# Recurrence of a linear-attention block: scores of all chunks first, in 32-column pieces, and the order of the next head's products

## The chip, the cores and the metric

The kernel runs on one core of a Trainium2 chip. The metric is the device time of one execution in microseconds. Names of engines: PE is TensorE, ACT is ScalarE, DVE is VectorE, POOL is GpSimd, SP issues most of the DMAs.

## The reference

The reference is two transformer blocks over 512 tokens with 16 meta tokens ahead of them (T = 528), model width 1024, all in float32. The first block has stick-breaking attention, differential attention and two MLPs. The second has forgetting attention, the HGRN2 recurrence, a gated mix of both and a mixture of 32 experts. Only the recurrence is touched here. It has 8 heads of key and value width 128. For each head the four projections of the normed input give q, the forget gate, v and the output gate. The reference writes it in chunks:

```
def hgrn2_chunk(state, chunk):
    q, log_f, k, v = chunk
    b = jnp.cumsum(log_f, axis=1)
    o_inter = jnp.einsum('bchk,bhkv->bchv', q * jnp.exp(b), state)
    diff = b[:, :, None] - b[:, None, :]
    decay = jnp.exp(jnp.where(causal[None, :, :, None, None], diff, -jnp.inf))
    scores = jnp.sum(q[:, :, None] * k[:, None] * decay, axis=-1)
    o_intra = jnp.einsum('btsh,bshv->bthv', scores, v)
    k_dec = k * jnp.exp(b_last[:, None] - b)
    new_state = jnp.exp(b_last)[..., None] * state + jnp.einsum('bshk,bshv->bhkv', k_dec, v)
```

The output of a head is then normed and multiplied by the sigmoid of its gate. The score of key s and query t, both in one chunk, needs the decay between them, for each of 128 key features.

## The kernel before

The kernel cuts the 512 tokens into four chunks of 128 (the meta tokens are a chunk of their own, of 16). The decay inside a chunk is split by levels. On level l (l = 0 to 6, m = 2^l) the tokens form pairs of neighbouring blocks of m tokens; a key in the first block and a query in the second meet on that level alone. R_x[:, l, :] holds for each token its key or query, multiplied by the exponential of the decay to or from the border between the two blocks. So the score of every pair s < t is one entry of R_x[l]^T R_x[l] for the one level on which they meet, and s = t is an entry of k^T q. A chunk takes seven products of 128x128x128 (L1070) and one for the diagonal (L1074). They fill two banks of PSUM (psA banks 0 and 1). DVE multiplies each bank by 0/1 masks (L2360, level_masks) into R_m and sums the eight layers into R_at[:, j, :] (L2363), the transposed score matrix of chunk j.

All products are in float32. The projections are split into high and low halves of type float32r: product(...) issues three matmuls for each of 8 tiles of the model width (L508 to L510), 24 of 512 columns for the queries and the output gates, 48 of 264 columns for the gates and the values, which also have the meta tokens. Their results stand in psG: queries and values in banks 0 and 1, gates and output gates in banks 2 and 3. Weights come by DMA into raw, ACT writes the high half (high, L1255), DVE the low half (low, L1790), and w_split is raised then. Slot 0 has the weights of queries and gates, slot 1 those of values and output gates.

The heads are pipelined by hand: hgrn_head(n) on PE does the recurrence of head n and the four projections of head n + 1 between its steps. The order on PE in one head is: transposes of R_v (L1044), transposes of R_kd (L1050), state updates into psA bank 2 (L1059), scores of chunk 0, the next head's queries' product, scores of chunk 1, its gates' product, outputs of chunk 0 (L1087 from the state, L1089 from the scores, into psA bank 3), scores of chunk 2, outputs of chunk 1, scores of chunk 3, outputs of chunks 2 and 3, its values' product, the norm sum (L1095), its output gates' product. Scores of the next chunk wait until DVE has read the banks (r_A), outputs wait for r_at, the values' product for w_split and for ACT's copy of the queries out of psG (r_q).

ACT does in one head: copy of v out of psG (R_v, L1644), the exponentials R_kd, R_d, R_eb (L1648 to L1650), copy of the transposed v (R_vt, L1653), the exponential of all seven levels at once (R_x, L1656), copy of the transposed keys (R_kt, L1658), the output gate's logarithm and exponential, a high half of weights, the gates' logarithm of the next head, its queries (R_q, L1630), its gates' exponential and logarithm, then the square and the root of the norm. DVE does: R_kd times keys (L2332), R_qb, 14 multiplications of R_x by keys and queries (L2339, L2340), R_g, the states R_S, the masks and sums, a low half of weights, the next head's gates (L2309 to L2318) with 14 differences into R_x (L2326, L2327), then the norm. The engines wait for each other by semaphores alone, and each runs its own list in order.

Of the kernel before, what the change touches and what calls it, by code (L numbers as in the profile page):

```python
# [33 lines left out]
P = 128  # L34
# [63 lines left out]
def build(nc, a):  # L98
# [5 lines left out]
    def sem(name):  # L104
        return top.enter_context(nc.semaphore(name))
# [108 lines left out]
    R_m = sb("R_m", [P, LEVELS + 1, P], ctx=ph)  # L214
# [115 lines left out]
    r_vT, r_kT, r_kvs, r_U, r_S, r_sc, r_A, r_at, r_o, r_sq, r_ss, r_r, r_end = (  # L330
        sem(f"hgrn_{x}") for x in ("v_turned", "k_turned", "turned_read", "updates", "states", "scores", "masked",
# [160 lines left out]
    def _(pe):  # L492
# [531 lines left out]
        def head_queries(n):  # L1024
            pe.wait_ge(w_split[0], use("c_h", n, 0) + 1)
            product(0, 0, 0, xhi[:, :, META:], xlo[:, :, META:], SEQ)

        def head_gates():
            product(1, 0, KC, xhi, xlo, T)
# [6 lines left out]
        def head_output_gates(n):  # L1036
            pe.wait_ge(r_fm, n + 1)
            product(1, 1, KC, xhi[:, :, META:], xlo[:, :, META:], SEQ)

        def hgrn_head(n, first=False, more=True):  # L1040
# [22 lines left out]
            for j in range(5):  # L1063
                if j < 4:
                    t = slice(j * P, (j + 1) * P)
                    for l in range(LEVELS):
                        if l % 4 == 0 and j:

                            pe.wait_ge(r_A, 8 * n + 2 * j - 1 + l // 4)
                        mm = pe.matmul(psA[:, l // 4, (l % 4) * P:(l % 4 + 1) * P], R_x[:, l, t], R_x[:, l, t],  # L1070
                                       start=(l % 4 == 0), stop=(l == 3), skip_group_check=True)
                        if l == 3:
                            mm.then_inc(r_sc, 1)
                    pe.matmul(psA[:, 1, 3 * P:4 * P], R_k[:, META + j * P:META + (j + 1) * P], R_q[:, t],  # L1074
                              start=False, stop=True, skip_group_check=True).then_inc(r_sc, 1)
# [6 lines left out]
                if j:  # L1082
                    c = j - 1
                    t = slice(c * P, (c + 1) * P)
                    if c == 0:
                        pe.wait_ge(r_S, n + 1)
                    pe.matmul(psA[:, 3, t], R_S[:, c, :], R_qb[:, t], start=(c == 0), stop=False, skip_group_check=True)  # L1087
                    pe.wait_ge(r_at, 4 * n + c + 1)
                    mm = pe.matmul(psA[:, 3, t], R_vt[:, c + 1, :], R_at[:, c, :], start=False, stop=(c == 3),  # L1089
                                   skip_group_check=True)  # L1090
# [7 lines left out]
        head_queries(0)  # L1098
        head_gates()
# [138 lines left out]
    def _(act):  # L1238
# [385 lines left out]
        def gates_log(n):  # L1624
            act.wait_ge(g_done, G0 + GC + 12 + 4 * n + 2)
            softplus_log(fold2(R_l[:, :]), psG[:, 2:4, 0:TH]).then_inc(r_fl, 1)

        def queries(n):
            act.wait_ge(g_done, G0 + GC + 12 + 4 * n + 1)
            act.activation(R_q[:, :], psG[:, 0, :], ACT.Copy, scale=P ** -0.5).then_inc(r_q, 1)  # L1630
# [8 lines left out]

        def hgrn_head(n, block1, block0):  # L1640
# [9 lines left out]
            act.activation(R_eb[:, :], R_b[:, META:], ACT.Exp).then_inc(r_eb, 1)  # L1650

# [3 lines left out]
            act.wait_ge(r_d, n + 1)  # L1655
            act.activation(R_x[:, :, :], R_x[:, :, :], ACT.Exp).then_inc(r_ex, 1)  # L1656
# [28 lines left out]
        queries(0)  # L1685
        gates_sigmoid(0)
        gates_to_log(0)
        high("c_h", 1, 0, GC + 12 + 2)
# [86 lines left out]
    def _(dve):  # L1775
# [528 lines left out]

        def gates(n):
# [24 lines left out]
        def hgrn_head(n, block1, block0, first=False):  # L2330
# [26 lines left out]
            for j in range(4):  # L2357
                for bank in range(2):
                    dve.wait_ge(r_sc, 8 * n + 2 * j + bank + 1)
                    dve.tensor_tensor(R_m[:, 4 * bank:4 * bank + 4, :], psA[:, bank, :].rearrange("p (l n) -> p l n", l=4),  # L2360
                                      level_masks[:, 4 * bank:4 * bank + 4, :], ALU.mult).then_inc(r_A, 1)
                dve.wait_ge(r_A, 8 * n + 2 * j + 2)
                dve.tensor_reduce(R_at[:, j, :], R_m[:, :, :].rearrange("p l n -> p n l"), AX.X, ALU.add).then_inc(r_at, 1)  # L2363
                if j < 3:
                    dve.wait_ge(r_at, 4 * n + j + 1)
# [13 lines left out]
        def heads(n):  # L2379
            own.body(n - 1, 10)  # L2380
            hgrn_head(n, ("c_h", n + 1), ("c_h", n + 2))
# [432 lines left out]
```

## Time and profile before

| | us |
|---|---|
| median of 3 runs | 3115.91 |
| lowest and highest | 3114.61, 3125.12 |
| the profiled execution | 3106.95 |
| its span | 3105.1 |

| engine | busy us | share of the span |
|---|---|---|
| PE, matmuls | 2737.2 | 88% |
| PE, weight loads | 2170.2 | 70% |
| DVE | 1442.4 | 46% |
| ACT | 917.4 | 30% |
| POOL | 60.8 | 2% |

Times are of one profiled execution. A matmul in float32 leaves two records, so the seven level products of a chunk are 14. Matmuls are pipelined: the duration of one is longer than the distance to the next. The granted clock is TensorE's, as a share of 2.4 GHz; it has two levels, 0.5 and 1.0, and a figure between them is a mean over a stretch.

### The profile page before, as it was taken

To read this page: it belongs to the slowest core of one execution; us is meant where nothing else is said; L and a number is where in the kernel's file an instruction comes from. 1 tells how busy PE (TensorE), PEld (TensorE's weight loads), DVE (VectorE), ACT (ScalarE), POOL (GpSimd) and SP (SyncE) were. 2 spreads that over 40 slices of the span, in tenths; PEclk is the share of its full clock that TensorE was granted. 3 is DMA by queue.
4 is the path that set the end of the run, shared out by engine and by line. 5 is a ranking of instruction groups with operands and counts; after the bars stand their busy time and mean duration, and the time that the engine had idled before them with its cause. 6 is when DMAs were issued, how large, how long until landed. Compare 5 with 4: busy or idle time off the path is not lost. (4 is left out here: it accounts for less than half of the span.)

```text
span 3105.1 us, 40079 instructions
## 1 busy us (share of the span) xinstructions
PE 2737.2 (88%) x15970; PEld 2170.2 (70%) x15970; DVE 1442.4 (46%) x2226; ACT 917.4 (30%) x1395; POOL 60.8 (2%) x168
## 2 busy tenths in 40 slices
PE   7999999999978987999997988888688879999994
PEld 6888789999957874788876767777566654544441
DVE  4222235545686766555555557777722332212112
ACT  3333332222343433222233433333322311111111
POOL 0101100000000000000000000000000000000001
PEclk9999899999988987999998978888798889999997
DMA  2001112222210110322221101111122439999995
GB/s 107 28 34 39 43 53 83 96 93 81 95 54 29 41 41 28 107 86 103 84 79 41 55 14 41 41 41 37 37 71 71 166 126 406 423 423 423 422 422 208
DMA packets 55969, 378.20 MB, mean 122 GB/s; under 512 B 6448, under 2 KB 6464, under 8 KB 13888
## 3 DMA queue, kind: packets, MB, share of 16 engines
q1 hardware_dynamic: 51552, 361.10, 30.1%
q0 software_dynamic: 4320, 15.73, 1.3%
q8 instruction: 70, 1.15, 0.1%
q14 instruction: 27, 0.22, 0.0%
HBM read 365.80 MB, written 11.01 MB: 121 GB/s over the span
## 5 line engine op out<-in xcount | busy, mean ns | idle before, releaser
L508 PE MATMUL psG<-xhi,whi 128*128 128x264 f32 (+1 forms) x1352 | 474.4, 351 | 66.7 <-DVE wlo L1790 37.4
L509 PE MATMUL psG<-xlo,whi 128*128 128x264 f32 (+1 forms) x1352 | 459.2, 340 | 0.0
L510 PE MATMUL psG<-xhi,wlo 128*128 128x264 f32 (+1 forms) x1352 | 456.3, 338 | 0.0
L1790 DVE TENSOR_TENSOR wlo<-raw,whi 128x2048 fp32r<-128x2048 f32 (+2 forms) x144 | 311.3, 2168 | 82.6 <-ACT whi L1255 82.4
L508 PEld LDWEIGHTS psG<-xhi,whi 128*128 128x128 f32 x1352 | 274.3, 203 | 107.1 <-issue 36.5
L1255 ACT ACTIVATE whi<-raw 128x2048 fp32r<-128x2048 f32 (+2 forms) x144 | 259.7, 1809 | 264.4 <-PE psG L510 142.3
L509 PEld LDWEIGHTS psG<-xlo,whi 128*128 128x128 f32 x1352 | 274.3, 203 | 24.7 <-issue 3.1
L510 PEld LDWEIGHTS psG<-xhi,wlo 128*128 128x128 f32 x1352 | 272.5, 202 | 23.1
L2568 DVE SCALAR_TENSOR_TENSOR E_s<-psA,E_l 128x512 f32<-128x512 f32 x17 | 11.8, 691 | 371.3 <-ACT E_l L1541 371.3
L1190 PE MATMUL psA<-E_rawF,E_xg 128*64 128x512 f32 x816 | 178.0, 592 | 0.8 <-DVE E_xg L2547 0.8
L1935 DVE TENSOR_TENSOR h<-h,psG 128x512 f32<-128x512 f32 (+1 forms) x152 | 102.1, 690 | 101.0 <-PE psG L510 100.5
L1190 PEld LDWEIGHTS psA<-E_rawF,E_xg 128*64 128x64 f32 x816 | 58.3, 137 | 117.1 <-issue 116.1
L1175 PEld LDWEIGHTS psG<-E_S,E_v 128*128 128x128 f32 x1088 | 124.5, 194 | 22.2 <-issue 22.2
L795 PE MATMUL psG<-xhi,whi 128*128 128x264 f32 (+1 forms) x400 | 127.3, 318 | 14.0 <-DVE C_hold L1846 10.3
L1175 PE MATMUL psG<-E_S,E_v 128*128 128x128 f32 x1088 | 127.7, 279 | 9.0 <-DVE E_S L2540 9.0
L1212 PE MATMUL psG<-E_rawB,E_hg 128*64 128x512 f32 x544 | 122.9, 605 | 11.7 <-ACT E_hg L1756 11.7
L1363 ACT ACTIVATE M_t<-M_r 128x528 f32<-128x528 f32 (+1 forms) x64 | 40.9, 639 | 294.1 <-DVE M_r L1963 294.1
L508 PE MATMUL psG<-M_hi,whi 128*128 128x264 f32 (+1 forms) x384 | 123.5, 322 | 0.0
L508 PE MATMUL psA<-M_hi,whi 128*128 128x264 f32 (+1 forms) x384 | 123.5, 322 | 0.0
L509 PE MATMUL psA<-xlo,whi 128*128 128x264 f32 (+1 forms) x384 | 123.3, 321 | 0.0
L509 PE MATMUL psG<-M_lo,whi 128*128 128x264 f32 (+1 forms) x384 | 123.2, 321 | 0.0
L510 PE MATMUL psG<-M_hi,wlo 128*128 128x264 f32 (+1 forms) x384 | 123.2, 321 | 0.0
(433 smaller groups left out, 5367.3 us busy)
## 6 DMA issues: line engine op xcount, KB each, us to landing
E_rawF<-in_w_moe SPq DMA_DIRECT2D x102, 1024.0 KB, 21.7
E_rawB<-in_w_moe SPq DMA_DIRECT2D x68, 1024.0 KB, 18.0
raw<-in_w_mlp SPq DMA_DIRECT2D x64, 1024.0 KB, 4.9
E_rawD<-in_w_moe SPq DMA_DIRECT2D x34, 1024.0 KB, 24.5
raw<-in_w_c_h SPq DMA_DIRECT2D x16, 1024.0 KB, 4.8
y_rows<-E_y POOLq DMA_DIRECT2D x17, 512.0 KB, 8.1
raw<-in_w_a_qkv SPq DMA_DIRECT2D x8, 1024.0 KB, 4.9
raw<-in_w_b_kv SPq DMA_DIRECT2D x8, 1024.0 KB, 4.9
```

The source lines that it names most:

```text
L508: pe.matmul(out, whi[:, wslot, wt], xh[:, k, lo:hi], start=(k == 0), stop=False)
L509: pe.matmul(out, whi[:, wslot, wt], xl[:, k, lo:hi], start=False, stop=False)
L510: mm = pe.matmul(out, wlo[:, wslot, wt], xh[:, k, lo:hi], start=False, stop=(k == ks - 1))
L795: pe.matmul(out, whi[:, wslot, wt], xhi[:, k, lo:hi], start=(k == 0), stop=False, skip_group_check=True)
L1175: mm = pe.matmul(psG[:, 2 + c // 4, (c % 4) * P:(c % 4 + 1) * P], E_v[:, t, c * P:(c + 1) * P], E_S[:, t, :], start=(c % 4 == 0 and t == 0 ...
L1190: mm = pe.matmul(psA[at, half, :], E_xg[:, k, at], raw_slot(p, j)[:, kk * D + half * EFF:kk * D + (half + 1) * EFF], start=(k == 0), stop= ...
L1212: mm = pe.matmul(psG[at, half, :], E_hg[:, k, at], raw_slot(p, j)[:, kk * D + half * 512:kk * D + (half + 1) * 512], start=(k == 0), stop= ...
L1255: act.activation(whi[:, s, 0:tiles * P], raw[:, s, 0:tiles * P], ACT.Copy).then_inc(w_high[s], 1)
L1363: act.activation(M_t[:, j, 0:tok], M_r[:, j, 0:tok], ACT.Square).then_inc(m_t, 1)
L1790: dve.tensor_tensor(wlo[:, s, 0:tiles * P], raw[:, s, 0:tiles * P], whi[:, s, 0:tiles * P].bitcast(F32), ALU.subtract).then_inc(w_split[s], 1)
L1935: dve.tensor_tensor(hm, hm, src, ALU.add).then_inc(r_add, 1)
L2568: dve.scalar_tensor_tensor(out=E_s[:, :], in0=psA[:, 0, :], scalar=0.0, in1=E_l[:, :], op0=ALU.min, op1=ALU.subtract).then_inc(e_min, 1)
```

## The change

The scores of a chunk are computed in narrower pieces, that write only where a mask could let something through. Levels 0 to 4 and the diagonal: each of the four blocks of 32 tokens against itself, 32x32, with the output on the block's own 32 partitions. Level 5: two pieces, the first 32 tokens of each half against the second 32. Level 6: one piece of 64x64. These are 27 matmuls for each chunk, in place of 8. One bank of PSUM holds two chunks, so all four chunks are done in one go, with no wait between them. DVE then masks and sums each bank once (384 elements for each partition, not four times 1024 for each head), and puts R_at together with seven copies; three of them move data between partitions. R_at is set to zero once and the masks are copied into R_mask once, ahead of the first head.

On PE the order is now: transposes, updates, all scores, the next head's gates' product, its queries' product, all outputs, its values' product, norm sum, its output gates' product. The first head's products change places as well.

On ACT R_kd, R_d, R_eb and R_x come ahead of the copies R_v and R_vt, and the next head's queries behind its gates' exponential and logarithm. On DVE the weights' low half and the next head's gates stay behind R_at.

```diff
-    R_m = sb("R_m", [P, LEVELS + 1, P], ctx=ph)
+    R_m = sb("R_m", [P, 2, 2, 6, 32], ctx=ph)
+    R_mask = sb("R_mask", [P, 6, 32], ctx=ph)
...
-        def head_queries(n):
+        def head_gates(n, first=False):
             pe.wait_ge(w_split[0], use("c_h", n, 0) + 1)
+            if not first:
+                pe.wait_ge(r_gm, n)
+            product(1, 0, KC, xhi, xlo, T)
+
+        def head_queries():
             product(0, 0, 0, xhi[:, :, META:], xlo[:, :, META:], SEQ)
-
-        def head_gates():
-            product(1, 0, KC, xhi, xlo, T)
...
+        def chunk_scores(j):
+            bank, at = j // 2, (j % 2) * 8 * 32
+
+            def tokens(lo, hi):
+                return slice(j * P + lo, j * P + hi)
+            for l in range(6):
+                for b in range(4):
+                    own, to = tokens(32 * b, 32 * b + 32), slice(32 * b, 32 * b + 32)
+                    out = psA[to, bank, at + 32 * l:at + 32 * l + 32]
+                    start = l == 0 and j % 2 == 0
+                    if l < 5:
+                        pe.matmul(out, R_x[:, l, own], R_x[:, l, own], start=start, stop=False, skip_group_check=True)
+                    else:
+                        pe.matmul(out, R_k[:, META + own.start:META + own.stop], R_q[:, own], start=start, stop=False,
+                                  skip_group_check=True)
+            for b in range(2):
+                pe.matmul(psA[32 * b:32 * b + 32, bank, at + 192:at + 224], R_x[:, 5, tokens(64 * b, 64 * b + 32)],
+                          R_x[:, 5, tokens(64 * b + 32, 64 * b + 64)], start=False, stop=False, skip_group_check=True)
+            return pe.matmul(psA[64:P, bank, at + 192:at + 256], R_x[:, 6, tokens(0, 64)], R_x[:, 6, tokens(64, P)],
+                             start=False, stop=True, skip_group_check=True)
...
             pe.wait_ge(r_x, n + 1)
-            for j in range(5):
-                if j < 4:
-                    t = slice(j * P, (j + 1) * P)
-                    for l in range(LEVELS):
-                        if l % 4 == 0 and j:
-
-                            pe.wait_ge(r_A, 8 * n + 2 * j - 1 + l // 4)
-                        mm = pe.matmul(psA[:, l // 4, (l % 4) * P:(l % 4 + 1) * P], R_x[:, l, t], R_x[:, l, t],
-                                       start=(l % 4 == 0), stop=(l == 3), skip_group_check=True)
...
-                if j == 0 and more:
-
-                    pe.wait_ge(r_gm, n + 1)
-                    head_queries(n + 1)
-                if j == 1 and more:
-                    head_gates()
...
+            for bank in range(2):
+                chunk_scores(2 * bank)
+                chunk_scores(2 * bank + 1).then_inc(r_sc, 1)
+            if more:
+                head_gates(n + 1)
+                head_queries()
+            pe.wait_ge(r_S, n + 1)
+            pe.wait_ge(r_at, n + 1)
+            for c in range(4):
+                t = slice(c * P, (c + 1) * P)
+                pe.matmul(psA[:, 3, t], R_S[:, c, :], R_qb[:, t], start=(c == 0), stop=False, skip_group_check=True)
+                mm = pe.matmul(psA[:, 3, t], R_vt[:, c + 1, :], R_at[:, c, :], start=False, stop=(c == 3),
+                               skip_group_check=True)
             mm.then_inc(r_o, 1)
...
-            act.wait_ge(g_done, G0 + g + 3)
-            act.activation(fold2(R_v[:, :]), psG[:, 0:2, 0:TH], ACT.Copy).then_inc(r_v, 1)
             act.wait_ge(r_b, n + 1)
...
             act.activation(R_eb[:, :], R_b[:, META:], ACT.Exp).then_inc(r_eb, 1)
+            act.wait_ge(r_d, n + 1)
+            act.activation(R_x[:, :, :], R_x[:, :, :], ACT.Exp).then_inc(r_ex, 1)
+            act.wait_ge(g_done, G0 + g + 3)
+            act.activation(fold2(R_v[:, :]), psG[:, 0:2, 0:TH], ACT.Copy).then_inc(r_v, 1)
...
-            act.wait_ge(r_d, n + 1)
-            act.activation(R_x[:, :, :], R_x[:, :, :], ACT.Exp).then_inc(r_ex, 1)
...
                 gates_log(n + 1)
-
-                act.wait_ge(r_at, 4 * n + 4)
+            if block0:
+                gates_sigmoid(n + 1)
+                gates_to_log(n + 1)
+
+                act.wait_ge(r_at, n + 1)
                 queries(n + 1)
-                gates_sigmoid(n + 1)
             act.wait_ge(r_o, n + 1)
             act.activation(R_sq[:, :], psA[:, 3, :], ACT.Square).then_inc(r_sq, 1)
-            if block0:
-                gates_to_log(n + 1)
...
+        for b in range(4):
+            rows = slice(32 * b, 32 * b + 32)
+            own.mark(dve.tensor_copy(R_mask[rows, 0:5, :], level_masks[rows, 0:5, rows]))
+            own.mark(dve.tensor_copy(R_mask[rows, 5:6, :], level_masks[rows, 7:8, rows]))
+        own.done(dve.memset(R_at[:, :, :], 0.0))
...
-            for j in range(4):
-                for bank in range(2):
-                    dve.wait_ge(r_sc, 8 * n + 2 * j + bank + 1)
-                    dve.tensor_tensor(R_m[:, 4 * bank:4 * bank + 4, :], psA[:, bank, :].rearrange("p (l n) -> p l n", l=4),
-                                      level_masks[:, 4 * bank:4 * bank + 4, :], ALU.mult).then_inc(r_A, 1)
-                dve.wait_ge(r_A, 8 * n + 2 * j + 2)
-                dve.tensor_reduce(R_at[:, j, :], R_m[:, :, :].rearrange("p l n -> p n l"), AX.X, ALU.add).then_inc(r_at, 1)
...
+            for bank in range(2):
+                dve.wait_ge(r_sc, 2 * n + bank + 1)
+                within = psA[:, bank, :].rearrange("p (j x) -> p j x", j=2)[:, :, 0:192]
+                own.done(dve.tensor_tensor(R_m[:, bank, :, :, :].rearrange("p j l n -> p j (l n)"), within,
+                                           R_mask[:, :, :].rearrange("p (o l) n -> p o (l n)", o=1).broadcast_to([P, 2, 192]),
+                                           ALU.mult))
+                own.done(dve.tensor_reduce(R_t[:, 64 * bank:64 * bank + 64].rearrange("p (j n) -> p j n", j=2),
+                                           R_m[:, bank, :, :, :].rearrange("p j l n -> p j n l"), AX.X, ALU.add))
+            beside = psA[:, 0:2, :].rearrange("p b (j x) -> p (b j) x", j=2)
+            dve.tensor_copy(R_at[0:64, :, 64:P], beside[64:P, :, 192:256])
+            dve.tensor_copy(R_at[0:32, :, 32:64], beside[0:32, :, 192:224])
+            dve.tensor_copy(R_at[64:96, :, 96:P], beside[32:64, :, 192:224])
+            for b in range(4):
+                rows = slice(32 * b, 32 * b + 32)
+                ins = dve.tensor_copy(R_at[rows, :, rows], R_t[rows, 0:P].rearrange("p (j n) -> p j n", j=4))
+            ins.then_inc(r_at, 1)
```

## Rows read from the trace of the kernel before

**Rows 1.** The page's first line.

```profile
span 3105.1 us, 40079 instructions
```

**Rows 2.** Windows: from:to, length, busy us of each engine (records), granted clock, DMA.

```profile
1820.00:2236.00 416.00, 327.31 (x1922) 289.67 (x1920) 298.36 (x474) 147.32 (x243) 0.00 (x0) 0.83 0.11 39
...
1944.07:1953.51 9.44, 4.03 (x19) 2.73 (x17) 8.55 (x19) 6.26 (x9) 0.00 (x0) 0.68 0.33 111
1953.51:1956.94 3.43, 3.43 (x16) 3.43 (x17) 2.48 (x6) 2.43 (x2) 0.00 (x0) 0.50 0.00 0
1956.94:1962.98 6.04, 6.04 (x27) 4.93 (x27) 2.69 (x2) 0.00 (x0) 0.00 (x0) 0.93 0.00 0
1962.98:1964.68 1.70, 1.70 (x18) 1.70 (x16) 0.61 (x1) 0.00 (x0) 0.00 (x0) 1.00 0.00 0
1964.68:1970.62 5.94, 5.94 (x51) 5.94 (x50) 2.77 (x3) 0.00 (x0) 0.00 (x0) 1.00 0.00 0
1970.62:1975.09 4.47, 4.47 (x43) 4.47 (x42) 2.69 (x3) 1.90 (x3) 0.00 (x0) 1.00 0.00 0
1975.09:1981.35 6.26, 1.89 (x10) 1.21 (x9) 6.10 (x6) 0.60 (x1) 0.00 (x0) 0.75 0.00 0
1981.35:1988.94 7.59, 7.59 (x48) 7.59 (x49) 5.70 (x13) 1.77 (x3) 0.00 (x0) 0.75 0.38 138
1988.94:1995.36 6.42, 6.42 (x29) 4.85 (x27) 5.73 (x12) 5.32 (x13) 0.00 (x0) 1.00 0.00 0
```

**Rows 3.** PE's waits, 1841 to 2236: total us, times, longest.

```profile
PE psA L1089 <- DVE R_at L2363: 23.6, 18, 2.6
PE psG L1050 <- DVE R_kd L2332: 16.9, 7, 2.5
```

**Rows 4.** Time line of PE: start, us, instruction, [idle before it, releaser].

```profile
1937.65 1.02 PE L1095 MATMUL psA<-R_sq,con 128*128 128x512 f32 x2
...
1979.08 0.79 PE L1089 MATMUL psA<-R_at,R_vt 128*128 128x128 f32 x2 [2.60 <-DVE R_at L2363]
1981.35 0.58 PE L508 MATMUL psG<-xhi,whi 128*128 128x264 f32 x1 [1.48 <-DVE wlo L1790]
```

**Rows 5.** DVE: two lines by tile (ns min/median/max), two of its time line.

```profile
L2360 DVE TENSOR_TENSOR R_m<-psA,C_con x64: 678/692/693, 1851.9 to 2223.3; 128x512 f32<-128x512 f32 x64
L2363 DVE TENSOR_REDUCE R_at<-R_m x32: 1871/1928/2003, 1854.4 to 2224.0; 128x128 f32<-128x1024 f32 x32
...
1948.67 0.43 DVE L2339 TENSOR_TENSOR R_x<-R_x,R_k 128x256 f32<-128x256 f32 x1 [0.89 <-ACT R_x L1656]
...
1978.94 2.28 DVE L1790 TENSOR_TENSOR wlo<-raw,whi 128x2048 fp32r<-128x2048 f32 x1
```

**Rows 6.** Time line of ACT in the same head.

```profile
1941.68 0.59 ACT L1644 ACTIVATE R_v<-psG 128x528 f32<-128x528 f32 x1
...
1943.62 0.62 ACT L1650 ACTIVATE R_eb<-R_b 128x512 f32<-128x512 f32 x1
...
1945.47 3.17 ACT L1656 ACTIVATE R_x<-R_x 128x3584 f32<-128x3584 f32 x1
```

**Rows 7.** PE elsewhere: narrow records (by line, ns; start times), dense runs, a handover.

```profile
L629 PE MATMUL psA<-A_w,A_vt x10: 179/209/273, 62.4 to 63.0; 128*64 128x16 f32 x8, 128*64 128x128 f32 x2
...
61.69 0.28 PE L510 MATMUL psG<-xhi,wlo 128*128 128x264 f32 x1
61.90 0.43 PE L629 MATMUL psA<-A_w,A_vt 128*64 128x256 f32 x1
...
2602.96 10.47 PE L1190 MATMUL psA<-E_rawF,E_xg 128*64 128x512 f32 x48
...
2616.80 7.41 PE L1175 MATMUL psG<-E_S,E_v 128*128 128x128 f32 x64
```

**Rows 8.** PE in the first head, and the last head's scores and outputs (windows).

```profile
1828.90 0.36 PE L508 MATMUL psG<-xhi,whi 128*128 128x264 f32 x1 [2.69 <-ACT R_q L1630]
...
2209.61:2226.40 16.79, 12.76 (x80) 11.42 (x80) 15.20 (x18) 2.43 (x2) 0.00 (x0) 0.88 0.01 1
```

More of the change, by code:

```diff
@@ L329, in build @@
                                    "levels"))
-    r_vT, r_kT, r_kvs, r_U, r_S, r_sc, r_A, r_at, r_o, r_sq, r_ss, r_r, r_end = (
-        sem(f"hgrn_{x}") for x in ("v_turned", "k_turned", "turned_read", "updates", "states", "scores", "masked",
+    r_vT, r_kT, r_kvs, r_U, r_S, r_sc, r_at, r_o, r_sq, r_ss, r_r, r_end = (
+        sem(f"hgrn_{x}") for x in ("v_turned", "k_turned", "turned_read", "updates", "states", "scores",
                                    "matrix", "outputs", "squares", "norm_sums", "root", "head_over"))
@@ L1062, in hgrn_head @@
             pe.wait_ge(r_x, n + 1)
-            for j in range(5):
-                if j < 4:
-                    t = slice(j * P, (j + 1) * P)
-                    for l in range(LEVELS):
-                        if l % 4 == 0 and j:
-                            pe.wait_ge(r_A, 8 * n + 2 * j - 1 + l // 4)
-                        mm = pe.matmul(psA[:, l // 4, (l % 4) * P:(l % 4 + 1) * P], R_x[:, l, t], R_x[:, l, t],
-                                       start=(l % 4 == 0), stop=(l == 3), skip_group_check=True)
[L1072 to L1075, printed above, removed]
-                if j == 0 and more:
-                    pe.wait_ge(r_gm, n + 1)
-                    head_queries(n + 1)
-                if j == 1 and more:
-                    head_gates()
[L1082 to L1090, printed above, removed]
+            for bank in range(2):
[11 more added lines that the diff above has]
+                               skip_group_check=True)
             mm.then_inc(r_o, 1)
@@ L1097, in hgrn_head @@
                 head_output_gates(n + 1)
-        head_queries(0)
-        head_gates()
+        head_gates(0, True)
+        head_queries()
         head_values(0)
@@ L1624, in gates_log @@
         def gates_log(n):
-            act.wait_ge(g_done, G0 + GC + 12 + 4 * n + 2)
+            act.wait_ge(g_done, G0 + GC + 12 + 4 * n + 1)
             softplus_log(fold2(R_l[:, :]), psG[:, 2:4, 0:TH]).then_inc(r_fl, 1)
-        def queries(n):
-            act.wait_ge(g_done, G0 + GC + 12 + 4 * n + 1)
-            act.activation(R_q[:, :], psG[:, 0, :], ACT.Copy, scale=P ** -0.5).then_inc(r_q, 1)
         def gates_sigmoid(n):
@@ L1638, in gates_to_log, with queries @@
             act.activation(R_s[:, :], R_s[:, :], ACT.Ln).then_inc(r_lf, 1)
+        def queries(n):
+            act.wait_ge(g_done, G0 + GC + 12 + 4 * n + 2)
+            act.activation(R_q[:, :], psG[:, 0, :], ACT.Copy, scale=P ** -0.5).then_inc(r_q, 1)
         def hgrn_head(n, block1, block0):
             g = GC + 12 + 4 * n
-            act.wait_ge(g_done, G0 + g + 3)
-            act.activation(fold2(R_v[:, :]), psG[:, 0:2, 0:TH], ACT.Copy).then_inc(r_v, 1)
             act.wait_ge(r_b, n + 1)
@@ L1684, in _ @@
         gates_log(0)
-        queries(0)
         gates_sigmoid(0)
         gates_to_log(0)
+        queries(0)
         high("c_h", 1, 0, GC + 12 + 2)
@@ L2379, in heads @@
         def heads(n):
-            own.body(n - 1, 10)
+            own.body(n - 1, 14)
             hgrn_head(n, ("c_h", n + 1), ("c_h", n + 2))
```

2 lines of the change are left out of this document (removed).

## Prediction

> **What bounds the kernel now.** The change touches one phase, the recurrence of the second block. The page's first line gives the whole, 3105.1 us [rows 1]. The view of windows comes next: the recurrence is 416 us of the span, with TensorE (PE) busy for 327 and a granted clock of 0.83; so PE is idle for 89 us there and slow in part of the rest [rows 2]. The line L1095 stands once per head and repeats after 51.29 us (1937.65 and 1988.94) [rows 4], so I read one steady head by stretches, from the end of the last product of one head, 1944.07, to the same point of the next, 1995.36 [rows 2]. It divides so: preparation 9.44 (two sets of transposes, state updates, three waits); scores of chunk 0 3.43 at half clock; the queries' product 6.04; scores of chunk 1 1.70; the gates' product 5.94; the stretch of chunks 2 and 3 with two outputs 4.47; a tail of outputs that wait for VectorE (DVE) 6.26, of which PE is busy 1.89; the values' product 7.59 at clock 0.75; norm sum and output gates 6.42. The sum is 51.29.
>
> The list of waits says who ends the idle time: outputs for the DVE reduction R_at 23.6 us, transposes for R_kd 16.9, with smaller ones behind them [rows 3]. The time line shows the tail: L1089 starts after 2.60 idle, L508 after another 1.48 [rows 4], and then the values' product takes 7.59 for the same 48 records that the gates' product does in 5.94, for its clock is 0.75 on the mean [rows 2]. DVE is the chain in that tail: per chunk two multiplies of 0.69 and a reduction of 1.93, then the 2.28 us of L1790 [rows 5]. PE is the bound engine otherwise; ScalarE (ACT) and DVE matter only where they end a wait.
>
> **The tail, removed.** All scores now go first, then gates' product, queries' product, the eight output products, the values' product. R_at is needed only after two products. DVE's tail behind the last score is half a bank: a multiply of 128x384 (estimate 0.53, by width from 0.69), a reduction of 384 (0.75, by width from 1.93), seven small copies (0.2 to 0.4 each, 1.8 in all), with handovers 3.2 us [rows 5]. Then L1790, 2.28. That is 5.5 us under a cover of 5.94 + 5.57 us of products (the queries' as the output gates': 6.42 less 0.85 of L1095); uncovered it would cost its 5.5. So the 6.26 tail shrinks to its busy part: eight outputs are 16 records of 0.112, 1.80 us, in the hot state. The values' product starts after them with its weights split and R_q read (0.6 us of ACT, as R_v's copy [rows 6], under the output products), at full clock: 5.85, as the gates' 5.94 without the end of a score. The gates' chain (ACT three functions, DVE, ACT, DVE, ACT, scan, 14 differences, about 11.5 us) starts 5.6 us earlier than the end of the second product and is over before the norm sum. Fixed parts of a new head behind the scores: 5.94 + 5.57 + 1.80 + 5.85 + 6.42 = 25.6 us.
>
> **The part ahead of the scores.** ACT now makes kd, eb (L1648 to L1650, 2.07 us) and the long R_x (3.17) ahead of R_v. Counted from the end of the weights' high half at 1941.68 [rows 6], and taking R_v's 0.49 out: kd and eb, which end at 1944.24 now, to 1943.75, R_x to 1946.9, R_v to 1947.4. PE's first transposes, at 1944.07 now [rows 2], wait for that until 1947.45: a new wait of 3.4 us, in which the queue of PE holds everything. Then transposes 0.7, R_vt 0.85, R_kd's transposes 0.95, R_kt 0.7, updates 2.37 with handovers: 1953.1. On DVE the R_x multiplies start at 1947.8 instead of 1948.67 [rows 5] and end at 1952.6. So the scores begin at 1953.1 to 1953.3 against 1953.51. The waits for R_kd and R_x are exchanged for one for R_v; I book 9.2 for 9.44.
>
> **The scores, the unknown.** Before: 8 products a chunk, 16 records, 3.43 us cold (0.214 each) and 1.70 to 1.80 hot (0.11 each) [rows 2]. Over a head 8.7 us. After: 24 + 2 + 1 = 27 products a chunk, 108 a head, 216 records, each 32 columns wide. No row has such a record. Bounds: (a) the nearest is the run of 16-column products on 64-wide weights, L629: eight starts from 62.6 to 63.0, so about 0.058 us each, all in one column group [rows 7]. (b) L1190, 64-wide products in alternating groups: 48 records of 512 columns take 10.47 us, 0.218 each, where a record over the whole array takes 0.43 (L1095: 1.02 for two, less 0.59, the duration of one with its drain); groups run in pairs [rows 4, 7]. So half of 0.058, 0.03, is the lower end; it needs TensorE to be fed that fast for 216 records. (c) The longest dense run that shows sustained feeding is L1175, 64 records in 7.41 us, 0.116 with its end, 0.112 from start to start [rows 7]: the upper end. I take 0.058 for the first 4.2 us, which are cold as now (clock 0.50 from 1953.51 to about 1957.8), 72 records, and 0.045, midway between (a) and (b), for the other 144: 4.2 + 6.5 = 10.7 us. Handing the array from one width to another: L629 starts 0.21 behind a record that takes 0.12, so 0.09 each [rows 7], eight times a head, 0.8 (ends 0 and 1.6). Scores S = 11.5 us; ends 6.9 + 0.8 = 7.5 and 24.2 + 0.8 = 25. The clock after them: c = 0.4, between 0 (hot) and 1.7 (the values' product now, 7.59 against 5.94).
>
> The Trainium skill (TensorEngine Tiling (Array Packing), Performance Considerations, Instruction Overhead) says that about 60 cycles go into any matmul however narrow, and that a tiling factor should not be taken from a dimension that is already small. That speaks against this change: 32 columns would be paid as 60. By it 216 records would be 5.4 us hot, an estimate below my lower end, which is rival 1's ground.
>
> **The sum.** New head: 9.2 + S + c + 25.6 = 34.8 + 11.9 = 46.7 against 51.29: -4.6, over seven transitions (heads 0 to 7) -32. First head, once: gates first lets the chain to R_q finish under the queries' product, and most of the 2.69 us wait before the values' product at 1828.90 goes (-1.9) [rows 8]; ACT is early enough there that no wait for R_v arises, the scores of head 0 start about 4.6 us sooner than the 9.2 booked. -6.5. Last head: no products cover DVE. Now 16.79 us from the first score to the last output [rows 8]; then S + 3.2 + 1.8 = 16.5, with 0.24 from the preparation: -0.5. The masks' eight copies and a memset at the phase's start lie on an idle DVE (PE is in its first product): 0; uncovered under 3 us. Total -32.6 - 6.5 - 0.5 = about -39 us. The profiled execution took 3106.95 us (span 3105.1); 3068 is its new value. The median of the runs is 3115.9, 9 us above; on it the forecast is 3077.
>
> **Rivals.** In general the change is -6.5 + 7 x (S + c - 16.5) + (S - 12) us.
> (1) Groups overlap fully and records come at 0.031: S = 7.5, c = 0.4: -71 us, 3045. For it speaks L1190. Against it: a cold start at the preparation, and no run of that density anywhere.
> (2) Slower than before: PE can't be fed with LDWEIGHTS and MATMUL pairs faster than some floor per pair. Before has 64 records a head in the scores, after 216, so a floor that is invisible now sets S. It decides from S = 16.4, which is (16.4 - 0.8) / 216 = 0.072 us a record. At the 0.112 of L1175 S = 25, c = 0.4: +69 us, 3185; at 0.085 S = 19.2: +22, 3138. Against it: L629's eight at 0.058; but they could have been queued up beforehand, 216 can't all be. The Trainium skill (TensorE: Matmul & The Clock Gate, Part 1, "Wait — 56ns, not 53.3ns?") gives some 62 ns of sequencer time per matmul where instructions aren't decoded in hardware. By that, an estimate, S would be 14.2 and the gain about 18 us.
> (3) A wash: the scores stay cold to the end, 0.062 a record with 1.6 for handovers, S = 15.0 and c = 1.7: -2 us, 3114. For it speaks that the transposes and updates ahead of the scores run now and the clock stays at 0.5 all the same [rows 2]; narrow products may do no more for it.
> (4) The reordering does nothing, because the gates' chain or R_r becomes late in the tail's place. The cover computed above leaves 5 us on DVE, so this is small and I fold it in (3).
>
> **How the numbers follow.** Forecast (S from 9 to 14.3) 0.50, giving 3056 to 3100; rival 1 0.22; rival 3 0.14; rival 2 0.14. The range leaves out the far half of rival 1 and most of rival 2: 3046 to 3120. A measurement of this kernel tells 0.5% (15.6 us) from no change. Faster by more: forecast and rival 1, less a small part of the forecast's upper end, 0.71. Within: rival 3 and the near edge of rival 2, 0.16. Slower: 0.13.
>
> **What would show it.** L1070 and its sisters should spread over 10 to 13 us a head, at 0.05 a record; L1089 and the values' product should have no idle time in front of them; L1044 should have a new wait of about 3.4 us for R_v; the distance of L1095 should be 46 to 48 us. The clock in the values' product should be 1.00. The forecast is wrong if a score record costs over 0.07 or under 0.035, or if the products behind the scores start cold.

## The result, and the profile after

The kernel after the change takes 3022.3 us (median of four runs, 3013.1 to 3023.9); the kernel before, run beside it, 3115.5. The ratio is 0.969, with an interval of 0.966 to 0.972: 93 us less. The forecast was 3077, with 3046 as the lower end of its range. The change is faster, as predicted, but the gain is more than twice the forecast 39 us, and also more than rival 1 allowed (3045).

The page's first line and its lines on the engines, after, against [rows 1]:

```profile
span 3022.2 us, 42430 instructions
PE 2696.9 (89%) x17186; PEld 2126.7 (70%) x17186; DVE 1378.0 (46%) x2227; ACT 918.9 (30%) x1395; POOL 61.0 (2%) x168
```

The recurrence, called the phase below, goes from its first product to the first product behind it (the mixing product, which waits for DVE in both kernels). It is shown in the view of windows. First the kernel before, then the kernel after; the columns are those of [rows 2].

```profile
1811.82:2242.79 430.97, 335.49 (x1945) 296.17 (x1945) 305.04 (x484) 152.30 (x252) 0.00 (x0) 0.82 0.11 38
```

```profile
1821.11:2156.94 335.83, 282.50 (x3161) 242.67 (x3161) 240.43 (x485) 153.72 (x252) 0.00 (x0) 0.86 0.15 49
...
1922.54:1932.03 9.49, 4.79 (x18) 3.15 (x18) 8.96 (x19) 6.41 (x9) 0.00 (x0) 0.69 0.34 110
1932.03:1937.00 4.97, 4.97 (x218) 4.32 (x217) 2.80 (x7) 2.43 (x2) 0.00 (x0) 0.57 0.00 0
1937.00:1942.97 5.97, 5.97 (x49) 5.97 (x50) 5.57 (x10) 0.00 (x0) 0.00 (x0) 1.00 0.00 0
1942.97:1948.46 5.49, 5.49 (x26) 4.43 (x25) 1.82 (x3) 2.93 (x5) 0.00 (x0) 1.00 0.58 191
1948.46:1950.24 1.78, 1.78 (x18) 1.78 (x16) 1.45 (x2) 0.79 (x2) 0.00 (x0) 1.00 0.00 0
1950.24:1956.10 5.86, 5.86 (x50) 5.86 (x49) 4.60 (x14) 0.60 (x1) 0.00 (x0) 1.00 0.00 0
1956.10:1962.54 6.44, 6.44 (x28) 4.71 (x26) 3.80 (x6) 5.35 (x13) 0.00 (x0) 1.00 0.00 0
1962.54:1971.56 9.02, 4.32 (x19) 2.95 (x18) 8.91 (x19) 6.35 (x9) 0.00 (x0) 0.75 0.36 116
1971.56:1975.82 4.26, 4.26 (x218) 3.73 (x217) 2.84 (x7) 2.43 (x2) 0.00 (x0) 0.73 0.00 0
```

The phase lost 95.1 us. The span around it, work that the change doesn't touch, is 12 us longer in this execution than in that of before (the phase begins 9 us later). So the phase, and not the span, is what the experiments are read by below. The phase too differs from one execution to the next: in a second profiled execution of the kernel after it takes 332.8 us, since the first norm sum comes 4.0 us earlier there and the heads behind it take 0.9 longer together. So small differences are read by the distance of heads. From one norm sum to the next, over heads 0 to 6, a head now takes 39.39 us on the mean (39.53 in the second execution) instead of 51.27, so 11.9 less.

A head reads: preparation 9.49 (9.02 in the next), scores 4.97 (4.26), gates' product 5.97, queries' product 5.49, eight outputs 1.78, values' product 5.86, norm sum and output gates 6.44. The tail of 6.26 us [rows 2] is gone, and all four products of this head run at the full clock. The stretch that was forecast wrong is the second: 4.97 and 4.26 us where 11.5 was in the sum. The time line of PE there, over three of the four chunks:

```profile
1925.88 0.97 PE L1071 MATMUL psG<-con,R_v 128*128 128x128 f32 x4 [3.14 <-ACT R_v L1664]
...
1932.03 0.76 PE L1057 MATMUL psA<-R_x 128*32 128x32 f32 x40
1932.59 0.31 PE L1059 MATMUL psA<-R_q,R_k 128*32 128x32 f32 x8
1932.69 0.30 PE L1062 MATMUL psA<-R_x 128*32 128x32 f32 x4
1932.92 0.48 PE L1064 MATMUL psA<-R_x 128*64 128x64 f32 x2
1933.33 0.76 PE L1057 MATMUL psA<-R_x 128*32 128x32 f32 x40
...
1948.46 0.38 PE L1100 MATMUL psA<-R_qb,R_S 128*128 128x128 f32 x2
...
2136.48 0.77 PE L1100 MATMUL psA<-R_qb,R_S 128*128 128x128 f32 x2 [3.62 <-DVE R_at L2389]
...
2139.60 0.63 PE L1101 MATMUL psA<-R_at,R_vt 128*128 128x128 f32 x2
```

"Cold" means half clock here and "hot" full clock. A chunk's 54 records (27 products of two) take 1.30 us cold (1932.03 to 1933.33). The line with 40 of them spans 0.76 us, with the duration of the last one, about 0.24; so they start 0.013 us from each other on the mean. The forecast had 0.058 there. The outputs (1948.46) start with no idle time, as forecast; only in the last head, at 2136.48, does PE wait for R_at, because no product of a next head lies in between.

PE's waits, 1850 to 2150, against [rows 3]:

```profile
PE psG L1071 <- ACT R_v L1664: 21.5, 7, 3.1
PE psG L1077 <- ACT R_vt L1668: 5.9, 7, 0.9
PE psA L1086 <- ACT R_kt L1671: 5.8, 8, 0.7
PE psA L1100 <- DVE R_at L2389: 3.6, 1, 3.6
```

Of the two waits of [rows 3], that for R_kd (16.9) is gone and that for R_at (23.6) is left once, in the last head. The announced wait for R_v stands in their place: 3.1 us in each of seven heads, forecast 3.4. The two small ones below it are 0.7 to 0.9 us a time. DVE behind the last score:

```profile
1937.04 0.56 DVE L2378 TENSOR_TENSOR R_m<-psA,R_mask 128x384 f32<-128x384 f32 x1 [0.91 <-PE psA L1064]
1937.63 0.85 DVE L2381 TENSOR_REDUCE R_t<-R_m 128x64 f32<-128x384 f32 x1
1938.52 0.43 DVE L2384 COPY R_at<-psA 64x256 f32<-64x256 f32 x1
...
1939.55 0.92 DVE L2389 COPY R_at<-R_t 32x128 f32<-32x128 f32 x4
1940.50 2.29 DVE L1802 TENSOR_TENSOR wlo<-raw,whi 128x2048 fp32r<-128x2048 f32 x1
```

That is 3.4 us to R_at (forecast 3.2) and 2.3 for the low half, over at 1942.8, under products that run until 1948.46.

### The profile page after: what moved, and what is told of

The parts are those of the page before. It is cut to its first block and busy times, and to the rows that moved or that the text cites. A ratio compares the mean times of both kernels' runs of the same rounds, so it can differ in the third digit from the quotient of the medians.

```text
span 3022.2 us, 42430 instructions
## 1 busy us (share of the span) xinstructions
PE 2696.9 (89%) x17186; PEld 2126.7 (70%) x17186; DVE 1378.0 (46%) x2227; ACT 918.9 (30%) x1395; POOL 61.0 (2%) x168
```

## The experiments

Three questions: what sets the narrow records' time (as many at once as there are groups in turn, or the feeding of PE, or pairs of groups); how the gain divides between narrow scores and new order; and where the idle time that is left sits. The phase takes 431.0 us before and 335.8 after. Where a time below has no ratio beside it, the kernel was executed once. "Scores" of a head are counted from their first record to the first record of the product behind them: 4.1 to 5.1 us over heads 0 to 6 of the kernel after, with a mean of 4.6.

**Wide scores in the new order.** The loops of a chunk's scores are replaced by the eight 128-wide products of before, with everything else as after. The scores that DVE then reads are not the reference's, other tokens go to other experts, and the expert phase behind takes far longer (line L1176 has 8256 records there for 1088), 2.09 times the whole of before. So the recurrence alone is read.

```diff
-            for l in range(6):
-                for b in range(4):
...
+            for l in range(8):
+                mm = pe.matmul(psA[:, bank, (l % 4) * P:(l % 4 + 1) * P], w, m, start=(l == 0 and j % 2 == 0), ...)
```

> The new order of everything, but the scores of a chunk as 8 products of 128x128x128 again, as in the kernel before (64 records a head instead of 216). They are written over one another inside the chunk's bank, so DVE has the same work as in the changed kernel and the scores are not the reference's. Theory A (most of the gain is the order: R_at's chain under two products, values' product at full clock; the narrow form is worth only the difference of the score stretches): about 20 records cold at 0.213 and 44 hot at 0.112 make 9.1 us of scores against 4.97 in the changed kernel, +4.1 us a head, +33 in all: 3055 us. Rival B (the narrow scores carry the gain, the order little): the time goes back to near the kernel before, 3090 us or more.

```profile
1937.23 3.19 PE L1052 MATMUL psA<-R_x 128*128 128x128 f32 x14
...
1946.17 0.37 PE L509 MATMUL psG<-xhi,whi 128*128 128x264 f32 x1
```

The phase takes 366.4 us, 30.6 more than after (33 was expected), a head 43.61, so 4.2 more. Its scores take 8.9 us in the head shown (1937.23 to 1946.17), and over heads 1 to 6 they take 8.7 on the mean against 4.5: the same 4.2. The narrow records are worth 4.2 us a head once the order is new; and the order, with DVE's short tail, is worth 51.27 - 43.61 = 7.7 alone.

**Narrow scores in the old order.** The queries' product stands behind the scores of chunks 0 and 1, the gates' product behind those of 2 and 3, and ACT's list is that of before. All outputs stay behind both products.

```diff
                 if more and bank == 0:
+                    pe.wait_ge(r_gm, n + 1)
+                    head_queries(n + 1)
...
-                head_gates(n + 1)
-                head_queries()
+                head_gates()
```

> The narrow scores and DVE's short tail, with the old order else: queries' product (after chunks 0 and 1) ahead of the gates', outputs behind both; ACT in its old order (R_v, kd, R_vt, R_x; queries' copy ahead of the gates' exponential). Theory A (the gates' product first is worth something of its own, since its chain over ACT and DVE to the 14 differences is 12 us long and has only outputs, values and norm sum, 8.5 us, to hide in when it starts at the second product's end): the norm on DVE starts 2.6 us later in each head, R_q comes 0.7 us late for the values' product; +4 to +5 us a head, about 3055 us. Rival B (product order is indifferent): 3022 us.

```profile
PE psG L1075 <- DVE R_kd L2350: 22.2, 7, 3.7
PE psA L1055 <- DVE R_x L2358: 9.5, 7, 1.9
...
PE psG L509 <- ACT R_q L1650: 5.3, 7, 0.8
```

3044.3 us, ratio 0.977 (0.973 to 0.980); phase 355.9, a head 41.14. In this list nothing waits for R_at at all: with the short tail on DVE, the gates' product of 5.9 us already covers it. So the narrow scores and the short tail alone remove 10.1 of the 11.9 us a head, and the new order adds 1.75, less than half of what was expected. The two parts overlap: each kernel (-7.7 and -10.1) has the short tail on DVE and takes away idle time in the same place, so their sum of 17.8 is not to be had.

**Other turns of the groups.** The loops over levels and groups are exchanged, so that one group gets all its levels before the next; and, in the second kernel, groups take turns in pairs. The work and the results are the same.

```diff
-            for l in range(6):
-                for b in range(4):
+            for b in range(4):
+                for l in range(6):
```

```diff
-            for l in range(6):
-                for b in range(4):
+            for l, b in [(l, 2 * h + b) for h in range(2) for l in range(6) for b in range(2)]:
```

> The changed kernel with the loops over levels and blocks exchanged: six products in a row go to the same 32 columns of the array, then the next group. Same products, same number. Theory A (the 14 ns a record at half clock are 53 ns of work, 64 steps at 1.2 GHz, spread over four column groups that run at once): in one group they follow each other at 53 ns cold and about 30 hot; the score stretch grows from 4.97 to some 8.5 us, +28 us in all, 3050 us. Rival B (what sets 14 ns is the feed of instructions, whatever group they go to): no change, 3022 us.

> The changed kernel with the scores alternating between two column groups (blocks 0 and 1 through all levels, then blocks 2 and 3). Theory A (as many records at once as there are groups in the sequence): 27 ns a record cold, 14 to 16 hot; score stretch 6.6 us against 4.97, about +12 us, 3034 us. This is the bound that the prediction took for the lower end. Rival B (the feed sets it): 3022 us. Rival C (only neighbours in order overlap, two at a time, whatever the number of groups): no change either.

The time lines of PE in a head's scores, one group in turn, first at half clock and then, in the last line, at full clock:

```profile
1934.06 0.77 PE L1057 MATMUL psA<-R_x 128*32 128x32 f32 x12
...
1935.60 0.51 PE L1057 MATMUL psA<-R_x 128*32 128x32 f32 x6
...
1936.51 0.53 PE L1057 MATMUL psA<-R_x 128*32 128x32 f32 x12
...
1937.47 0.35 PE L1057 MATMUL psA<-R_x 128*32 128x32 f32 x6
```

Two groups in turn, at half clock:

```profile
1973.87 0.78 PE L1057 MATMUL psA<-R_x 128*32 128x32 f32 x24
...
1974.51 0.52 PE L1057 MATMUL psA<-R_x 128*32 128x32 f32 x12
...
1975.53 0.78 PE L1057 MATMUL psA<-R_x 128*32 128x32 f32 x24
```

Six records of one group span 0.51 us, twelve of two groups 0.52 and forty of four groups 0.76 (above). Less the last record's own duration, some 0.24, that is 0.054, 0.026 and 0.013 us from record to record at half clock. The first lines, of 12 and 24 records, are not used for this: two and four of their records are of the groups that come next, which start before the groups ahead of them are through. A chunk, from its first record to that of the next, takes 2.45, 1.66 and 1.30 us cold. The phase takes 359.2, 339.7 and 335.8 us, a head 42.43, 40.62 and 39.39, the execution 3041.2, 3030.5 and 3022.3. The records and their count are the same, so the 3.0 us a head (23 in the phase) between the first and the last are the order of two loops and nothing else. What two groups cost against four is 1.2 us a head; their phases, 3.9 us apart, differ little more than two executions of one kernel do. Feeding is not what limits the kernels with one and two groups: with four groups the same number of instructions goes through a chunk in little more than half the time. Nor are pairs a limit. Both kernels came out below what was expected of them, 3050 and 3034. Their scores take 7.0 to 8.1 and 4.2 to 5.8 us over heads 0 to 6, against 8.5 and 6.6, since part of the chunks is hot. With one group the six records at full clock span 0.35 us, less 0.20 for the last: 0.03 us each, not 0.054.

**Outputs ahead of the next head's products.** The gates' and queries' products are moved behind the eight outputs; scores narrow.

```diff
-            if more:
-                head_gates(n + 1)
-                head_queries()
...
                 mm.then_inc(r_o, 1)
+            if more:
+                head_gates(n + 1)
+                head_queries()
```

> The changed kernel with the eight output products right behind the scores, ahead of the next head's gates' and queries' products. Theory A (the order hides DVE's tail): PE waits 3.6 us for R_at in each head, as it does in the last one now; R_q, which had the outputs as a cover, comes 0.8 us late; +4.4 us over seven heads, 3053 us, and up to 3075 if the wait costs the clock in the gates' product too. Rival B (the tail would be absorbed elsewhere, in slack of the norm): 3022 to 3030 us.

```profile
PE psA L1097 <- DVE R_at L2389: 25.3, 7, 3.9
...
PE psG L509 <- ACT R_q L1650: 4.5, 6, 0.9
```

The outputs of one head and the product behind them:

```profile
1953.87 0.77 PE L1097 MATMUL psA<-R_qb,R_S 128*128 128x128 f32 x2 [3.56 <-DVE R_at L2389]
...
1957.28 0.57 PE L509 MATMUL psG<-xhi,whi 128*128 128x264 f32 x1
```

3070.8 us, near the 3075 that was expected if the wait costs the clock too; phase 380.8, a head 46.41, so 7.0 more than after. The waits account for 3.6 a head at the outputs (25.3 over 7) and 0.75 at the values' product; most of the rest goes with the clock. In the head shown the eight outputs behind that idle time take 3.41 us to the next product (1953.87 to 1957.28), where they take 1.70 behind a product, and the gates' product too begins at half clock. Cover for DVE's tail is worth more than its length.

**A longer tail on DVE, in the new and the old order.** Four reductions of 1024 elements (8.11 us) are put ahead of the copies into R_at.

```diff
+            for _ in range(4):
+                own.done(dve.tensor_reduce(R_t[:, 256:384], R_x[:, 0:2, :]..., AX.X, ALU.add))
             beside = psA[:, 0:2, :].rearrange("p b (j x) -> p (b j) x", j=2)
```

> The changed kernel with four more reductions of 1024 elements on DVE (about 1.9 us each, 7.7 in a head, into an unused part of R_t), between the sums of the banks and the copies into R_at: DVE's work behind the scores is about as long as the kernel before had it. Theory A (the new order of the products is a cover of 5.9 + 5.5 us ahead of R_at's use): PE waits nowhere for R_at; what is left is that the next head's gates' chain on DVE starts later, +0 to +2 us a head, 3022 to 3038 us. Rival B (the tail is gone only because DVE's work is short, the order has no part in it): PE waits for R_at in each head, +5 us or more a head, 3060 us.

> The same four reductions in the kernel that has the narrow scores in the old order (3044 us). Theory A: only the gates' product, 5.9 us, stands between the last score and R_at's first use, and DVE now needs 11 us for it: PE waits 5 us for R_at and then for the weights' low half behind it, +6 to +8 us a head, some 3095 us, so that narrow scores alone would be worth little with the old amount of work on DVE. Rival B: 3055 us or less, DVE has slack in this order too.

The waits of PE, 1850 to 2150, in the new order:

```profile
PE psG L509 <- ACT R_q L1650: 25.3, 6, 4.3
PE psG L1071 <- ACT R_v L1664: 18.8, 6, 3.1
...
PE psA L1100 <- DVE R_at L2392: 0.4, 2, 0.2
```

ACT's wait there for DVE's step in the next head's gates, 1850 to 2190 (in the kernel after it is 5.4 us in seven times):

```profile
ACT R_s L1642 <- DVE R_s L2327: 46.7, 7, 6.7
```

PE in the old order:

```profile
PE psA L1100 <- DVE R_at L2392: 33.1, 6, 5.6
...
```

New order 3080.6 us, a head 46.12 (6.7 more than after); old order 3095.6, 48.06 (6.9 more than the kernel with narrow scores in the old order). Both expectations of the first missed (3022 to 3038, and 3060); the second came out as expected, at some 3095. The cover for R_at holds, as the 11.5 us of the two products say: 0.4 us of waiting in six heads. But the values' product waits 4.2 us for R_q: ACT's copy of R_q stands in its queue behind the gates' exponential and logarithm of the next head, and these wait for DVE's steps, which stand behind the long tail. The new order moves the exposure from R_at to R_q; it doesn't end it. The two kernels also divide the gain: narrow scores with the long tail in the old order are 3.2 us a head below the kernel before (51.27 to 48.06), the short tail takes another 6.9 (to 41.14) and the new order 1.75 (to 39.39). The long tail stands wholly behind the last score here and not beside the scores as before, so the division is a rough one; but most of the gain is DVE's shorter work.

**The preparation: R_v's copy, and the weights' split.** Three kernels change ACT's list. In the first R_v comes first and the long exponential R_x last, as before the change. In the second R_v comes first and R_x stays where the change put it. The third adds that the split of the next head's first weights (slot 0; ACT's high half, DVE's low half) is moved from the head's end to behind the preparation.

The move of R_v, which all three have:

```diff
+            act.wait_ge(g_done, G0 + g + 3)
+            act.activation(fold2(R_v[:, :]), psG[:, 0:2, 0:TH], ACT.Copy).then_inc(r_v, 1)
             act.wait_ge(r_b, n + 1)
...
-            act.wait_ge(g_done, G0 + g + 3)
-            act.activation(fold2(R_v[:, :]), psG[:, 0:2, 0:TH], ACT.Copy).then_inc(r_v, 1)
```

> The changed kernel with ACT's list as before at the head's start: R_v, kd, eb, R_vt, R_x, R_kt. Theory A (the wait for R_v, 3.1 us a head, is an exchange for those for R_kd, R_kt and R_x that were there before): scores start 9.4 us behind the last product instead of 9.0 to 9.5, 3019 to 3026 us, no difference. Rival B (the new wait is a pure loss): 3022 - 20 = about 3000 us. Rival C (R_x early is a real gain): 3035 us.

> The changed kernel with only the copy R_v moved back to ACT's first place; R_vt stays behind R_x. Theory A: PE's first transposes start with no wait, R_vt is copied as soon as R_x is done (0.5 us later than now, for R_v goes ahead of it), and the chain of transposes and copies ends 1 us sooner; the R_x products on DVE end at the same time as the updates and take over as the last wait; -0.9 to -1.1 us a head, about 3014 us. Rival B (R_x on DVE is already last, nothing gained): 3022 us.

> As v_first, and the split of the next head's slot 0 weights (ACT's high half, DVE's low half, 1.8 and 2.3 us) moved from ahead of the head's preparation to behind R_kt on ACT and behind the R_x products on DVE; the gates' product that needs them starts some 8 us later. Theory A (the preparation is a chain of ACT and DVE with these two in front of it): scores start 2.8 us sooner in each head, 3000 us. Rival B (the split now ends behind the scores and PE waits for it, or DVE's masks are late): 3015 us or more.

PE's waits with the old list:

```profile
PE psG L1077 <- DVE R_kd L2350: 16.9, 7, 2.5
PE psA L1057 <- DVE R_x L2358: 16.6, 8, 2.4
...
```

With R_v alone moved:

```profile
PE psG L1077 <- ACT R_vt L1668: 22.2, 7, 3.2
...
PE psA L1057 <- DVE R_x L2358: 4.7, 7, 1.2
```

With the split moved too:

```profile
...
PE psG L1077 <- ACT R_vt L1668: 10.0, 7, 1.5
PE psA L1057 <- DVE R_x L2358: 8.2, 8, 1.5
...
```

The means below are over heads 1 to 6; in the kernel after the preparation takes 9.3 us, the scores 4.5 and the gates' product 5.96.

Old list: 3035.3 us, ratio 0.974 (0.971 to 0.978), a head 40.52, 1.1 more than after. Its preparation lasts 9.44, much the same, so no difference was expected. But its scores take 5.0 us: in three of these six heads they run wholly at half clock, at 5.20. In three heads the gates' product begins at half clock too, and its mean is 6.4. The two account for the 1.1. R_v first: 3011.2 us, ratio 0.966 (0.963 to 0.969); a head 38.94, with a preparation of 8.46. That is 0.45 a head less than after, where 0.9 to 1.1 was expected, and the ratio isn't clear of that of the kernel after. Split moved too: 3006.8 us, ratio 0.964 (0.962 to 0.966), where 3000 was expected; phase 321.4, a head 37.56, preparation 6.33. Of the 3.0 us that the preparation lost, 1.8 came out of the head. Scores of 4.9 to 5.2 us took 0.6 of the rest, and the gates' product, 7.63 us in two of the six heads, the other 0.6, as in the kernel with the old list.

**The last kernel and the kernel after once more**, side by side in five rounds, without an edit.

> The changed kernel as it is, for the comparison with the next one on the same chip: 3015 to 3027 us.

> The version with R_v first on ACT and the split of the next head's weights behind the preparation, again, beside the changed kernel: 3000 to 3010 us, 0.4 to 0.6% below it. Its preparation was 6.33 us against 9.0 to 9.6, but only 1.8 us of the 2.8 came out of the distance between heads, since more of the scores ran at half clock.

The kernel after: 3020.4 us (3019.7 to 3028.9), ratio 0.9692 (0.9668 to 0.9716). With R_v first and the split moved: 3007.6 us (3005.7 to 3011.5), ratio 0.9645 (0.9623 to 0.9666). That is 12.7 us or 0.4% less. The two intervals, each against the kernel before, lie side by side without overlap; the runs themselves, made on one chip, don't overlap. The phase shows more clearly what the edits did: 321.4 against 332.8 us. This version beats both kernels.

## Why the prediction was wrong in size

**The step that failed: the scores' length S.** The prediction took 10.7 us for 216 records and 0.8 for handovers, S = 11.5. Measured are 4.1 to 5.1 us in all, with a mean of 4.6. Put into the prediction's own formula, S = 4.6 and c = 0 give -6.5 + 7 x (4.6 - 16.5) + (4.6 - 12) = -97 us; the phase shows -95. So nearly the whole miss, -39 against -95, is this one term. The price of a record had its lower bound too high. "Groups run in pairs" was read off L1190 [rows 7], a line that has only two groups, of 64 columns; that two ran together there bounds nothing for four. The kernel with pairs in turn has 0.026 us a record cold, the kernel with four 0.013. Rival 1 had 0.031 as full overlap, so its mechanism (overlap) is the right one, and its price was more than double.

The two parts of S missed in opposite directions. In a cold chunk of 1.30 us the 52 narrow records start within 0.72; the other 0.58 lie around its two 64-wide records and the way back to 32. Four such chunks have 2.3 us there, where the sum has 0.8 for handovers and 0.5 for the eight wide records. The narrow records, 0.72 us a chunk or 2.9 a head, were overpriced by far more: the sum has 10.2 for them.

**Bound (a) was a price of another width and clock.** The 0.058 read from L629 [rows 7] was put on the cold records. But L629 has 64-wide weights, and ran at full clock, as its window in the kernel before shows (columns as in [rows 2], 1.00 is the clock):

```profile
62.60:63.10 0.50, 0.50 (x10) 0.49 (x8) 0.12 (x1) 0.50 (x1) 0.00 (x0) 1.00 0.00 0
```

One group of 32 columns takes 0.054 a record cold and 0.03 hot. That 0.058 lies near the cold price is luck: 64 columns hot beside 32 columns cold. For hot records it is nearly twice the price of one group, and 0.045, which was taken for them, one and a half times. To go on from one group to four was the larger step: the narrow change has all four in turn, innermost.

**The clock, c.** Forecast 0.4, measured near 0: the gates' product takes 5.97 at clock 1.00 behind scores of clock 0.57. The scores were forecast cold for 4.2 us. A clock of 0.57 over 4.97 us is some 4.3 us cold, an estimate from the two levels, and 0.73 over 4.26 in the next head some 2.3.

**Rival 2, the feeding floor,** falls. From 0.072 us a record the change would have been slower; the kernel after shows 0.013 over 40 records, and 0.024 with a chunk's handovers (1.30 us over 54). The Trainium skill (TensorEngine Tiling (Array Packing), Performance Considerations, Instruction Overhead) has some 60 cycles for any matmul however narrow; at 1.2 GHz that is 0.050 us, an estimate by that page. With one group in turn the trace comes near that, with 0.054 for a record (a product has two); with four groups in turn it does not, with 0.013. The Trainium skill (TensorE: Matmul & The Clock Gate, Part 1, "Wait — 56ns, not 53.3ns?") has some 62 ns of sequencer time per matmul where instructions aren't decoded in hardware. Such a pace is not seen here: S would be 14.2 by it, an estimate, and it is 4.6.

**The other steps held, but for the last head.** The tail: removed, no idle time before outputs and values' product in heads that have a next one. The preparation: 9.0 to 9.6 for 9.2, with 3.1 for R_v instead of 3.4. The fixed part: 5.97 + 5.49 + 1.78 + 5.86 + 6.44 = 25.54 for 25.6. DVE's tail: 3.4 for 3.2, with the small copies at 1.9 for 1.8. The first head: its wait before the values' product is 0.86 instead of 2.69 [rows 8], and its preparation 5.14 instead of 9.44, together 6.1 of the 6.5. The last head: forecast 16.5 us by S + 3.2 + 1.8; measured 11.6 (2128.60 to 2140.23). With the S of that head, 4.3, the same sum gives 9.3; the outputs behind the idle time run cold, 3.75 for 1.8, which the prediction left out.

**What was not asked.** The prediction puts the removal of the tail down to the order and to DVE's shorter work together. The runs show that 10.1 of the 11.9 us a head come with narrow scores and the short tail in the old order already. The sum of the prediction has a small slip: it writes -32.6 for seven times -4.6, which is -32.2. Its own formula gives -39.2 for S = 11.5 and c = 0.4, the -39 that it states.

## To carry to other kernels

A bound read from a run with two column groups is a bound for two; count the groups that the new code has in turn, and put the loop over groups innermost, which was worth 23 us of phase here at no cost. Read the width and the granted clock of a row before its duration is carried over. When two edits remove the same idle time, cost each alone and both together: 7.7 and 10.1 made 11.9, not 17.8. Idle time taken out ahead of cold work comes back in part as longer cold work (1.8 of 3.0 us came out here), and a product moved as a cover moves the exposure to the next copy in ACT's queue.

## What the runs showed of the hardware

Narrow fp32 records on four column groups in turn come 0.013 us from each other at half clock, weight loads and all, where two groups give 0.026 and one 0.054. That is what comes out if each group keeps its own pace and the groups run at once. With one group in turn, some records of the next group start before the last ones of the group ahead (12 records before the first of L1059, where a group has 10).

At full clock and in one group the step from record to record is 0.03 us with 32-wide weights (here), 0.058 with 64-wide ones (L629) and 0.112 with 128-wide ones (L1175) [rows 7]; no run varies the width alone.

A change of width from 32 to 64 and back costs time: 52 narrow records start within 0.72 us, and the two 64-wide ones, from the last narrow record to the next chunk's first, take 0.58, at half clock. How much of it is the change and how much the records was not tested.

The same stream of scores was granted 0.57 in one head and 0.73 in the next, and the product behind it 1.00 in both.
